# Expert results weighted before their projection and summed in memory by accumulating transfers

**Profile.** The page is one execution under the profiler, slowest core; times in us unless marked ns, Lnnn a source line. Parts: engine busy times, 40 slices in busy tenths (PEclk is TensorE's granted clock), DMA queues, the critical chain, the costliest instruction groups (busy, mean ns, idle before and its releaser), DMA issues.

```text
span 706.5 us, 8796 instructions
## 1 busy us (share of the span) xinstructions
PE 595.2 (84%) x3024; PEld 466.1 (66%) x3024; DVE 432.0 (61%) x663; ACT 308.7 (44%) x500; POOL 189.8 (27%) x211
## 2 busy tenths in 40 slices
PE   3879996999998999999999974798979697989800
PEld 3438885998993576677787852676767586777600
DVE  3329456776029555455544578587777777787538
ACT  5215141313112455346501432477676768777421
POOL 2040222110003000000400012446757364652423
PEclk9978998999999999999999975999999999999955
DMA  9980200332624075041543161589889988888264
GB/s 334 387 269 1 103 17 21 113 127 69 238 74 169 1 284 193 1 172 71 198 192 147 60 215 48 216 332 365 291 324 345 328 303 313 315 311 311 79 263 188
DMA packets 42033, 137.56 MB, mean 195 GB/s; under 512 B 6444, under 2 KB 6460, under 8 KB 34192
## 3 DMA queue, kind: packets, MB, share of 16 engines
q1 hardware_dynamic: 32032, 115.91, 45.1%
q0 software_dynamic: 8976, 20.68, 8.1%
q10 hardware_dynamic: 992, 0.55, 0.3%
HBM read 131.83 MB, written 16.29 MB: 210 GB/s over the span
## 4 chain that ended last, share of the span: by engine, by line
PE 48%; DMA 20%; DVE 19%; ACT 5%; issue 4%; POOL 1%; SPq 1%; ACTq 0%; DVEq 0%; POOLq 0%
DMA big<-w 15%; PE bank L1316 10%; PE bank L1318 10%; PE bank L1317 10%; DVE big_r L1109 6%; PE bank L1487 3%; DMA big<-w_ada 3%; ACT big_r L760 3%; PE bank L1449 2%; PE bank L1465 2%; PE bank L1432 2%; PE bank L1312 2%; DVE hu L1050 2%; PE bank L1537 1%; PE bank L1451 1%
## 5 line engine op out<-in xcount | busy, mean ns | idle before, releaser
L1316 PE MATMUL bank<-big_r 128*128 128x512 f32 (+1 forms) x264 | 101.2, 383 | 3.3 <-DVE hu_r L920 3.3
L1109 DVE TENSOR_TENSOR big_r<-big,big_r 128x2048 fp32r<-128x2048 f32 x40 | 91.4, 2288 | 19.9 <-ACT big_r L760 19.7
L760 ACT ACTIVATE big_r<-big 128x2048 fp32r<-128x2048 f32 x40 | 76.7, 1917 | 48.9 <-DMA big<-w 47.5
L1317 PE MATMUL bank<-big_r 128*128 128x512 f32 x200 | 79.7, 399 | 0.0
L1318 PE MATMUL bank<-big_r 128*128 128x512 f32 (+1 forms) x184 | 66.9, 363 | 0.0
L1318 PE MATMUL bank<-big_r,hu_r 128*128 128x512 f32 x160 | 64.1, 401 | 0.0
L1316 PEld LDWEIGHTS bank<-big_r 128*128 128x128 f32 x264 | 54.8, 208 | 9.9 <-issue 3.4
L1316 PE MATMUL bank<-hu_r,rs_r 128*128 128x512 f32 x80 | 35.3, 442 | 27.3 <-ACT rs L809 16.3
L1317 PEld LDWEIGHTS bank<-big_r 128*128 128x128 f32 x200 | 42.8, 214 | 6.5
L588 POOL COPY small<-small 128x1 uint32 (+1 forms) x20 | 27.8, 1391 | 70.9 <-ACT rs L809 40.2
L515 POOL TENSOR_TENSOR small<-small 128x8 f32<-128x8 f32 (+1 forms) x15 | 21.5, 1432 | 92.2 <-DVE small L946 57.8
(11 more groups left out here) (257 smaller groups left out, 1402.2 us busy)
## 6 DMA issues: line engine op xcount, KB each, us to landing
big<-w SPq DMA_DIRECT2D x40, 1024.0 KB
big<-w_ada SPq DMA_DIRECT2D x12, 2048.0 KB, 14.7
big<-w_in SPq DMA_DIRECT2D x5, 2048.0 KB, 9.6
cc<-w SPq DMA_DIRECT2D x10, 1024.0 KB
xt<-w SPq DMA_DIRECT2D x10, 1024.0 KB
big<-slot_out SPq DMA_DIRECT2D x10, 512.0 KB, 7.3
big<-w_out SPq DMA_DIRECT2D x2, 2048.0 KB, 10.7
hu<-ada_rows POOLq DMA_DIRECT2D x6, 512.0 KB, 11.9
```

Of the source, the lines that this page charges most:

```text
L760: nc.scalar.activation(w13_hi[p][:, v, :], w13_raw[v], ACT.Copy).then_inc(w13_hi_ready, 1)
L1109: V.tensor_tensor(w13_lo[p][:, v, :], w13_raw[v], w13_hi[p][:, v, :].bitcast(F32), ALU.subtract).then_inc(w13_lo_ready, 1)
L1316: T.matmul(out, lhs[0], rhs[0], start=start, stop=False)
L1317: T.matmul(out, lhs[0], rhs[1], start=False, stop=False)
```

**Old kernel.**

- time, median of 3 runs: 701.74 us (699.96 to 710.32)
- the profiled execution's own time: 708.24 us
- its span in the profile: 706.5 us
- mean granted clock of TensorE: 0.931 of full speed
- busy: PE, DVE, ACT, POOL: 595.2, 432.0, 308.7, 189.8 us
- HBM read, written: 131.83 MB, 16.29 MB

**Computes.**

```python
def _moe(h, w_router, b_router, w1, w3, w2):
    t = h.reshape(B * L, D)
    s = jax.nn.sigmoid((t @ w_router).astype(jnp.float32))
    ...                                   # best group of 4 experts, the 2 best experts in it: idx
    w_sel = jnp.take_along_axis(s, idx, axis=-1)
    w_sel = w_sel / jnp.sum(w_sel, axis=-1, keepdims=True)
    gates = jnp.sum(jax.nn.one_hot(idx, N_EXPERTS, dtype=jnp.float32) * w_sel[..., None], axis=1)
    hid = jax.nn.silu(jnp.einsum('td,edf->tef', t, w1)) * jnp.einsum('td,edf->tef', t, w3)
    hid = hid * gates.astype(hid.dtype)[..., None]
    return jnp.einsum('tef,efd->td', hid, w2).reshape(B, L, D)

# in _trunk_layer
x = x + g1 * (jnp.concatenate([a, sg], axis=-1) @ w_out)
h2 = _rms_norm(x, norm2_w) * (1 + sc2) + sh2
x = x + g2 * _moe(h2, w_router, b_router, w1, w3, w2)
```

**Patch.** The gates are brought into the order of the slots by a second one-hot product and multiplied into hid. Each block's result rows are added to a zeroed table with one row for each token, by an accumulating scatter; a scatter waits until the one before it has landed. x is written to the outputs as soon as it is there. The tail loads one row for each token, multiplies by g2 and adds to the outputs by accumulating transfers.

```diff
-        slot_out = nc.dram_tensor("slot_out", (2 * TOK, D), F32, kind="Internal").ap()
+        moe_rows = nc.dram_tensor("moe_rows", (TOK, D), F32, kind="Internal").ap()
...
 @block.sync: among the first weight loads
+                if (kind, j) == ("in", 4):
+                    sp.wait_ge(zero_ready, 1)
+                    fill = moe_rows.rearrange("(p b) (v n) -> p (b v) n", p=P, n=256)
+                    sp.dma_start(fill, zero[:].unsqueeze(1).to_broadcast((P, fill.shape[1], 256))).then_inc(
+                        rows_zeroed, 16)
...
 @block.sync: the rows of h2
             for t in range(TILES):
+                sp.wait_ge(x1_ready, TILES + t + 1)
+                sp.dma_start(tile_rows(y_prompt, y_sample, t), x_sb[:, t, :]).then_inc(x1_out, 16)
                 sp.wait_ge(h2_ready, t + 1)
                 sp.dma_start(h2_rows[t * P:(t + 1) * P], h2[t % 2]).then_inc(h2_out[t % 2], 16)
...
 @block.sync: behind the loop
-            for p in range(2):
-                sp.wait_ge(y_stored[p], 16 * more + 16)
+            sp.wait_ge(w13_lo_ready, 4 * more + 4)
+            for cnd in range(2):
+                sp.dma_start(g2b[:, cnd, :], ada_rows[5, cnd].partition_broadcast(P)).then_inc(g2_in, 16)
+            sp.wait_ge(y_stored, 32 * more + 32)
             for t in range(TILES):
-                for j in range(2):
-                    sp.dma_start(y_in[t][j], slot_out[j * TOK + t * P:j * TOK + (t + 1) * P]).then_inc(back_in[t], 16)
-            for t in range(TILES):
-                if t < POOL_TILES:
-                    sp.wait_ge(fin_ready, t + 1)
-                else:
-                    sp.wait_ge(fin_last, t - POOL_TILES + 1)
-                sp.dma_start(tile_rows(y_prompt, y_sample, t), y_fin[t]).then_inc(fin_out, 16)
+                sp.dma_start(y_fin[t], moe_rows[t * P:(t + 1) * P]).then_inc(back_in[t], 16)
...
 @block.gpsimd
-            def scatter(up, p):
+            def scatter(up, p, ahead):
                 pool.wait_ge(y_act, 2 * up + 4)
-                nc.gpsimd.tensor_copy(row1[p], sidx_up[:, bass.ds(up, 1)]).then_inc(row_ready, 1)
+                if isinstance(ahead, int):
+                    pool.wait_ge(rows_zeroed, 16)
+                else:
+                    pool.wait_ge(y_stored, 16 * ahead)
+                nc.gpsimd.tensor_copy(row1[p], gidx_up[:, bass.ds(up, 1)]).then_inc(row_ready, 1)
                 pool.wait_ge(row_ready, up + 1)
                 hold(p)
-                nc.gpsimd.indirect_dma_start(out=slot_out, out_offset=bass.IndirectOffsetOnAxis(ap=row1[p], axis=0),
-                                             in_=y_sb[p], in_offset=None, bounds_check=2 * TOK - 1,
-                                             oob_is_err=False).then_inc(y_stored[p], 16)
+                nc.gpsimd.indirect_dma_start(out=moe_rows, out_offset=bass.IndirectOffsetOnAxis(ap=row1[p], axis=0),
+                                             in_=y_sb[p], in_offset=None, bounds_check=TOK - 1,
+                                             oob_is_err=False, compute_op=ALU.add).then_inc(y_stored, 16)
...
+            pool.wait_ge(gate_parts, 1)
+            for j in range(3):
+                nc.gpsimd.tensor_tensor(hot_g.rearrange("p (s j b) -> p s j b", j=3, b=28)[:, :, j, :],
+                                        hot_b.rearrange("p (s b) -> p s b", s=10),
+                                        gate_p[:, 10 * j:10 * j + 10].unsqueeze(2).to_broadcast((P, 10, 28)),
+                                        ALU.mult).then_inc(hot_g_ready, 1)
...
-            hold(2)
-            for t in range(POOL_TILES):
-                pool.wait_ge(fin_moe, t + 1)
-                nc.gpsimd.tensor_tensor(y_fin[t], y_fin[t], x_sb[:, t, :], ALU.add).then_inc(fin_ready, 1)
+            pool.wait_ge(x1_out, 16 * TILES)
+            for t in range(TILES):
+                pool.wait_ge(fin_ready, t + 1)
+                pool.dma_start(tile_rows(y_prompt, y_sample, t), y_fin[t], accum_op=ALU.add).then_inc(fin_out, 16)
...
 @block.scalar
-            act.wait_ge(gates_ready, 1)
-            for t in range(TILES):
-                act.wait_ge(back_in[t], 32)
-                nc.scalar.activation(y_fin[t], y_in[t][0], ACT.Copy, scale=gates[:, 0, t:t + 1]).then_inc(fin_first, 1)
...
 @block.vector: routing
-            link(V.tensor_scalar(far, banks[7][:, 128:156], float(-TOK), float(-TOK), ALU.is_ge, ALU.mult))
-            link(V.tensor_scalar(rows_f, banks[7][:, 128:156], float(2 * TOK), None, ALU.add))
-            link(V.tensor_tensor(far, far, rows_f, ALU.add))
-            V.tensor_copy(gidx, far).then_inc(gather_table, 1)
-            V.tensor_copy(sidx, rows_f).then_inc(rows_table, 1)
+            V.tensor_scalar(gidx, banks[7][:, 128:156], float(TOK), None, ALU.add).then_inc(gather_table, 1)
...
+            part = [gate_p[:, 10 * j:10 * j + 10] for j in range(3)]
+            link(V.tensor_copy(part[0], gates))
+            link(V.tensor_tensor(gate_r, gates, part[0], ALU.subtract))
+            link(V.tensor_scalar(part[1], gate_r, 2048.0, None, ALU.mult))
+            link(V.scalar_tensor_tensor(gate_r, gate_r, 2048.0, part[1], ALU.mult, ALU.subtract))
+            V.tensor_scalar(part[2], gate_r, 2048.0, None, ALU.mult).then_inc(gate_parts, 1)
+            def slot_gates():
+                dve.wait_ge(gate_inv, 1)
+                g = banks[7][:, 160:244].rearrange("p (j b) -> p j b", j=3)
+                link(V.tensor_scalar(gate_sum, g[:, 2, :], 2.0 ** -11, None, ALU.mult))
+                link(V.tensor_tensor(gate_sum, gate_sum, g[:, 1, :], ALU.add))
+                link(V.scalar_tensor_tensor(gslot, gate_sum, 2.0 ** -11, g[:, 0, :], ALU.mult, ALU.add))
...
-                V.tensor_tensor(hid[p], banks[6][:, DE:2 * DE], sil, ALU.mult).then_inc(hid_ready, 1)
+                gate = gslot[:, b:b + 1] if isinstance(b, int) else gslot[:, bass.ds(b, 1)]
+                V.scalar_tensor_tensor(hid[p], banks[6][:, DE:2 * DE], gate, sil, ALU.mult, ALU.mult).then_inc(hid_ready, 1)
...
 @block.vector: tail
             for t in range(TILES):
-                f = y_fin[t]
-                dve.wait_ge(back_in[t], 32)
-                dve.wait_ge(fin_first, t + 1)
-                link(V.scalar_tensor_tensor(f, y_in[t][1], gates[:, 1, t:t + 1], f, ALU.mult, ALU.add))
-                V.tensor_tensor(f, f, bc[:, 2, LAT if t else CTX, :], ALU.mult).then_inc(fin_moe, 1)
-                if t >= POOL_TILES:
-                    dve.wait_ge(fin_moe, t + 1)
-                    V.tensor_tensor(f, f, x_sb[:, t, :], ALU.add).then_inc(fin_last, 1)
+                dve.wait_ge(back_in[t], 16)
+                V.tensor_tensor(y_fin[t], y_fin[t], g2b[:, LAT if t else CTX, :], ALU.mult).then_inc(fin_ready, 1)
...
 @block.tensor: routing
-            for _ in range(5):
+            for _ in range(3):
                 keep_busy(banks[0][:])
+            pe.wait_ge(hot_g_ready, 3)
+            pe.wait_ge(gather_table, 1)
+            for s in range(10):
+                ins = T.matmul(banks[7][:, 160:244], hot_s[:, s * P:(s + 1) * P], hot_g[:, s * 84:(s + 1) * 84],
+                               start=(s == 0), stop=(s == 9))
+            ins.then_inc(gate_inv, 1)
```

More of the change, by code:

```diff
@@ L39 @@
 SHARED = EXPERTS // 2 - 1
-POOL_TILES = 3
 BEHIND = 3
@@ L89, in build @@
         w13_lo = [big_r[:, a:a + CHUNK].rearrange("p (v n) -> p v n", v=2) for a in (CHUNK, 4 * CHUNK)]
-        y_in = [[big[:, (2 * t + j) * D:(2 * t + j + 1) * D] for j in range(2)] for t in range(TILES)]
-        y_fin = [big[:, (2 * TILES + t) * D:(2 * TILES + t + 1) * D] for t in range(TILES)]
+        g2b = big[:, 0:2 * D].rearrange("p (c n) -> p c n", c=2)
+        y_fin = [big[:, (4 + t) * D:(5 + t) * D] for t in range(TILES)]
         hu, hu_r = sb_both("hu", KD * TOK + GROUPS * TOK)
@@ L98, in build @@
         bm = hu[:, 0:HEADS * 7 * P].rearrange("p (h v n) -> p h v n", h=HEADS, v=7)
-        bc = hu[:, 0:6 * D].rearrange("p (v c n) -> p v c n", v=3, c=2)
+        bc = hu[:, 0:4 * D].rearrange("p (v c n) -> p v c n", v=2, c=2)
         vvr, vvr_r = sb_both("vvr", TILES * AW)
@@ L187, in build @@
         rsum = cut(8)
-        rowid = cut(10)
+        tokid = cut(5)
         brt = cut(16)
-        gates = cut(10, ("p (k t) -> p k t", dict(k=2)))
         slot_u = cut(10, None, U32)
-        gidx = cut(28, None, U32)
-        sidx_up = cut(28 + BEHIND, None, U32)
-        sidx = sidx_up[:, BEHIND:]
+        last_pairs = cut(2, None, I32)
+        gidx_up = cut(28 + BEHIND, None, U32)
+        gidx = gidx_up[:, BEHIND:]
+        gslot = cut(28)
         ebi = cut(28, None, I32)
@@ L217, in build @@
         ring_in = [sem(f"ring_in{s}") for s in range(RING + 1)]
-        zero_ready, bias_ready = sem("zero_ready"), sem("bias_ready")
+        zero_ready, rows_zeroed, bias_ready = sem("zero_ready"), sem("rows_zeroed"), sem("bias_ready")
         fold_ready, ada1_done, bias_zeroed, rows_ready = [sem(n) for n in (
@@ L242, in build @@
```

(107 more changed lines are left out.)

**Forecast.** Bounds: in the loop DMA busy 84 to 90% and waits through weight loads, rounding and subtraction; behind it, loads and VectorE's tile operations. 701.7 - 9 (tail) + 2 (routing) + 5 (loop), about 700; predicted 699 us, range 685 to 713.

**Outcome.** The kernel now needs 2.3% more time.

The changed kernel took 722.88 us (median of 4, 718.53 to 725.60), the kernel before on the same chip 705.64 us (median of 4, 699.96 to 710.32): ratio 1.023, 95% interval 1.017 to 1.029. It is slower by about 17 us, and lies above the stated range. In the experiments the kernel before, run again beside them, had medians of 706.8 us. Medians take every execution, the ratios and their intervals only the fast ones (within 1.5% of the fastest of their kernel), so a ratio can differ a little from the quotient of the medians.

The account below looks back on a forecast made before the run.

Parts of the forecast that it names:

- The last scatter: Behind the expert loop: an accumulating last scatter takes 4 us, where the last scatter before took 2.1 us.
- The accumulating last transfers: End of the tail: transfers adding the residual to the outputs still run behind the products for 5 to 8 us.
- The tail as a whole: Behind the loop: half the bytes loaded, one product a tile; 22 to 25 us instead of 32.5, 9 us less.
- The routing: Before the loop: about 2 us longer, from nine more linked VectorE operations of 0.27 us, less three taken away.
- The loop: Expert loop, 20 blocks: accumulation also reads 5.2 MB, 16 us if all exposed; counted as 5 us since the rest overlaps.
- The strongest way to the other side: Loop: slow accumulating rows end each block's weight loads 1.5 us later, 30 us in all, 720 us; slower given 0.15.
- The zeroing and the early store of the residual: Before the loop: zeroing where DMA queues are idle (after 52 us), residual's store where half idle; cost nothing.

Follow-up runs that it names:

- a variant with the same first 400 us: Kernel after the change, with only the ten gate matmuls moved behind the first block's products with w1 and w3: 716.56 us.

**Why the prediction was wrong.**

What the runs show as the main cause: adding in the DMA engines. With plain stores in place of the accumulating scatters alone, the kernel took 708.8 us instead of 722.9; with plain stores in place of the accumulating last transfers alone, 713.9; with both, and the gates' matmuls moved behind the first block's products, 698.5, below the 706.8 of the kernel before. The prediction's sum priced what adding costs at a few microseconds in each place and had no term for scatters that queue behind one another or for the wait of TensorE in the routing. Part of the scatters' cost came through the order that accumulation into one table needs, each scatter behind the landing of the one before it: with the scatters going by turns to two tables it took 715.4 us.

- **The last scatter was priced at 4 us, as if it stood alone: this is the first step that failed.** It itself took 2.74. But scatters that wait for one another can't be priced by the last: the final blocks come 5 to 7 us apart in the kernel before, and their accumulating scatters took 7.4, 5.9, 4.7 and 2.7 us plus 1.1 to 1.5 between them, so three were open when the last matmul ended. From there to the first load back it took 12.9 us, before 4.5. The diff showed this wait, and the prediction never carried it through the last blocks, where they are short.
- **The accumulating last transfers were given 5 to 8 us behind the products: the second step that failed, 7 to 10 us too low.** The last product ended at 708.6 us and the kernel at 723.5: 14.9 us. With these five transfers as plain stores, and nothing else changed, it was 8.4 us, and the stretch from the first load back to the end fell from 25.0 to 18.7 us. Five to eight microseconds is about what 2.6 MB take at the loop's 330 GB/s; the accumulating transfers moved 2.53 MB in some 13 us, and held the engines 81 engine-us a MB (time of one DMA engine, summed over the 16) where plain ones hold 39. The page "Collectives: The Full Stack" of the Trainium skill, section "The bandwidth ceiling: the fold count and why AG ≠ RS ≠ AR", says of another use of the same adding that it costs because two sources are read, with a measured ratio of 1.93; the two traces here agree in size, with 81 to 39, a ratio of 2.1; whether it is the second read that costs, no run here shows.
- **The tail as a whole was forecast 9 us shorter and was 3 us longer**: 8.4 more from the last matmul to the first load back, 5.4 less from there to the end. Counted as the prediction did, from the issue of the last scatter, the tail was 27.7 us (32.6 before) where 22 to 25 were forecast; but that issue came 10.2 us behind the last matmul, 2.3 before. That half the rows are loaded and VectorE has one product of 1.2 us a tile did bring what it promised: with plain last transfers the last stretch is 18.7 us as against 30.4.
- **The routing was forecast 2 us longer and was 7.0.** The seven are the stretch from the last store of h2 to the first block's result (57.1 and 64.1 us). The small VectorE operations were counted, a wait across engines was not: TensorE stood 6.2 us for GpSimd's three products of one-hot rows and gates, which stood in the way of the first block's transposes though only the first block's hid needs the gates. With TensorE's ten matmuls on them moved behind the first block's products, and nothing else, the kernel took 716.6 us and the stretch 58.5, so the 2 us forecast were about right for what then remains. GpSimd was slow there while it ran beside VectorE: 2.6 and 2.7 us beside two subtractions, 0.65 for the same product behind them. The page "SBUF — State Buffer" of the Trainium skill, section "SBUF: two separate sides", has the two sharing one port pair as an exclusive lock, where the loser blocks for the whole instruction; the trace agrees, the two long ones are longer by 2.0 us each, and each ends about 0.5 us after a subtraction has ended.
- **The loop was forecast 5 us longer, and that held as far as single profiles tell.** It took 204.4 us in place of 200.8. All four profiles with accumulating scatters (the kernel after and three variants of it) have 200.9 to 206.6, mean 204.2; the three variants with plain scatters have 198.3 to 200.3, mean 199.2. Two profiles with the same loop code lie 3.5 us apart. The share of the DMA engines that gathers and scatters took went from 11.8% to 22.1%; the weight loads hid most of it.
- **The strongest way to the other side had the right agent in the wrong place.** It was 1.5 us more a block for the weight loads, 30 us, and 720 us in all; that this is close to the measured 722.9 is luck. The loop gave 4 to 5 us; the slow accumulation hurt behind the loop, where nothing runs beside it.
- **The zeroing and the early store of the residual were forecast to cost nothing, and no run speaks against it, but the reason given for the zeroing was wrong.** It was to fall where the DMA queues are idle, after 52 us; it was issued at 33.8 us, where the DMA share was 1.03. The fifth store of h2 was issued at 413.7 us before, and at 412.2 to 413.7 in four of the six variants, all of which have both transfers; in the other two it was issued at 415.4 and 417.1. In the profile of the kernel after it was 417.1, with a granted clock of 0.67 between 24 and 49 us instead of the 0.80 of before; a variant with the same first 400 us had 0.86 there. No run leaves the two transfers out.
- Forecast and measurement also start 4 us apart: the 701.7 us of before were a median of three executions, later medians of it were 705.6 and 706.8. The forecast difference of -2 us would still be far from the +16 to +17 that was measured.

**What to carry to other kernels.**

A transfer that adds is not a store that saves an engine's work: price it at twice the DMA time of a plain one (as the 4 KB rows here showed), read from rows of the same shape, and look first at the end of the kernel, where nothing hides it. Once transfers have to wait for one another, carry the row through the last blocks, at the pace at which those end, instead of pricing the last one. And when values are needed late (a gate that enters at hid), put the work that fetches them behind the first work that doesn't need them, in each engine's order, not only in the data's.

**What was not expected of the hardware.**

An accumulating scatter that moves no row at all took 2.74 us from issue to landing, a plain one 2.11, so there is a cost beside the rows; with 30 rows (a last but one block, 0.12 MB) it was 4.68 as against 2.62. The granted clock between 24 and 49 us differed between profiles of kernels that are alike or nearly alike up to there, 0.67, 0.80 and 0.86, and the rest of the kernel stood 3 to 5 us later where it was 0.67, as much as some of the effects studied; the stretches between fixed points told the two apart where the medians could not. Whether one table needs the wait between scatters was not tried. The page "DMA: Bandwidth & Descriptors" of the Trainium skill, section "Rules for kernel authors", says that a write that lands between an accumulating transfer's read and its own write is lost, and that one waits for the earlier transfer's semaphore; no run here shows it.
